# Three z tiles move into the forward sweep, whose exponents are chosen by predicated copy

## The diff under test

Five of the eight z tiles stay in the backward sweep; the last three are cut into 24 steps of 6 products that the forward sweep places between its own products (FILL steps per chunk). The forward sweep's exponents are made four heads at a time, without the mask products: one direction in one PSUM bank, the other in the next, and a predicated copy takes the second into the first on one side of the diagonal; exp is then taken once. The chunk's decayed state product is scaled in PSUM, and the values' products are accumulated onto it there. ScalarE copies the result out, and a GpSimd DMA adds it to the backward result in memory. The diagonal's second direction is worked into the skip weight of each head: phase 4 multiplies the two token factors, sums the products by 16 small matmuls, and stores a weight per token and head. Four instead of five u tiles are split in phase 5, after the sweep instead of in it; phase 6 loads and splits four. The order of the weight stream follows the tiles.

```diff
-SPLIT_EARLY = 5
+SPLIT_EARLY = 4
+BACK_Z = 5
+QUAD = 4
+FILL = (4, 4, 4, 4, 3, 3, 2, 0)
...
+            pe.wait_ge(s["own_in"], len(own_bc[0]) + len(own_bc[1]))
+            for g in range(NGRP):
+                for c0, c1, home in own_bc[g]:
+                    for c in range(c0, c1):
+                        ins = pe.matmul(own_sums[:, g * NC + c:g * NC + c + 1], home[:, (c - c0) * P:(c - c0 + 1) * P],
+                                        k.mean_col[:, :], start=True, stop=True)
+            ins.then_inc(s["own_out"], 1)
...
+            dve.wait_ge(s["silu"], 2 * XS0)
+            for g in range(NGRP):
+                for c0, c1, home in own_bc[g]:
+                    tt(home, v.bc[:, g, c0 * P:c1 * P], v.bc[:, NGRP + g, c0 * P:c1 * P], ALU.mult).then_inc(s["own_in"], 1)
...
-            dve.tensor_copy(v.square[:, 0, :], k.mats[:, IDENT, :]).then_inc(s["chain"], 1)
-            dve.tensor_copy(v.square[:, 1:3, :], v.consts[:, 0:2 * P].rearrange("p (r t) -> p r t", r=2)).then_inc(s["chain"], 1)
+            dve.wait_ge(s["own_out"], 1)
+            for g in range(NGRP):
+                hs = slice(g * HPG, (g + 1) * HPG)
+                rear = slice(SSM_HEADS + g * HPG, SSM_HEADS + (g + 1) * HPG)
+                ch.link(tt(v.own[:, :, hs], dt[:, 0:NC, rear], bc(own_sums[:, g * NC:(g + 1) * NC], 2, HPG), ALU.mult))
+            ch.link(stt(out=v.own[:, :, :], in0=v.own[:, :, :], scalar=1.0 * D_MODEL,
+                        in1=bc(v.rows[:, 64:64 + SSM_HEADS], 1, NC), op0=ALU.mult, op1=ALU.add))
...
             stream_load(sp, k, XBC_END + 4, UZ_END + 4)
             sp.wait_ge(s["z_out"], 16 * KT)
...
+            sp.wait_ge(s["d_out"], 16 * KT)
+            sp.wait_ge(s["st_done"], NC - 1)
+            sp.wait_ge(s["diag_done"], NC - 1)
+            sp.wait_ge(s["z_out"], 16 * KT)
+            for t in range(SPLIT_EARLY):
+                sp.dma_start(raw_u[t], d.u_scr[t, :, :]).then_inc(u_in[t], 16)
...
-            stream_split(pool, k, XBC_END + 2, UZ_END + 2)
+            stream_split(pool, k, XBC_END + 2, UZ_END - 1)
+            pool.wait_ge(s["y_back"], 16 * NC)
+            at = UZ_END - 1
+            for i in range(NC):
+                pool.wait_ge(s["y_ready"], NC + i + 1)
+                pool.dma_start(d.y_tok[i, :, :], y_of[i % 2], accum_op=ALU.add).then_inc(y_out[i % 2], 16)
+                if at < UZ_END + 2 and sum(FILL[:i + 2]) >= KT * (at - 1 - Z0):
+                    stream_split(pool, k, at, at + 1)
+                    at += 1
+            for q in range(2):
+                pool.wait_ge(y_out[q], 16 * NC // 2)
...
-                for q in range(0 if i else 1, 2):
-                    n = XBC_END + 2 * i + q
-                    gemm(pe, k, n, q, n // 2, v.a_hi, v.a_lo)
+                for n in ([u_tile(i)] if i else []) + ([z_tile(i)] if i < BACK_Z else []):
+                    gemm(pe, k, n, n % 2, n // 2, v.a_hi, v.a_lo)
...
-            def exponents(i):
-
-                pe.wait_ge(s["moving_ready"], i + 1)
-                for j in range(EXPS):
-                    g, r, use = j // 2, j % 2, EXPS * i + j
-                    if use >= 2:
-                        pe.wait_ge(s["e_ready"], use - 1)
-                    if i and j == 0:
-                        pe.wait_ge(s["cb_ready"], i)
+            def exponents(i, j):
+
+                pe.wait_ge(s["moving_ready"], QUADS * i + j + 1)
+                if i or j:
+                    pe.wait_ge(s["e_ready"], QUADS * i + j)
+                if i and j == 0:
+                    pe.wait_ge(s["cb_ready"], i)
+                for r in range(2):
                     rows = slice(r * P // 2, (r + 1) * P // 2)
-                    outs = [k.ps[:, 2 * r + b, :].rearrange("p (h t) -> p h t", t=P) for b in range(2)]
-                    for out in outs:
-                        pe.matmul(out, ident_r, bc(masks[r], 1, HPG // 2), start=True, stop=False)
-                    for b, out in enumerate(outs):
-                        at = g * HPG + b * HPG // 2
-                        ins = pe.matmul(out, v.l_rows[rows, here(i)], moving[rows, at:at + HPG // 2, :], start=False, stop=True)
-                    ins.then_inc(s["d_done"], 1)
+                    ins = pe.matmul(direction[r], v.l_rows[rows, here(i)], moving[rows, j * QUAD:(j + 1) * QUAD, :],
+                                    start=True, stop=True)
+                ins.then_inc(s["d_done"], 1)
+
+            def z_steps(count):
+                for _ in range(count):
+                    n, kt = Z0 + z_steps.at // KT, z_steps.at % KT
+                    if kt == 0:
+                        pe.wait_ge(k.w_split, n + 1)
+                        if n == Z0:
+                            pe.wait_ge(k.pair_free[1], u_tile(KT - 2) // 2 + 1)
+                        else:
+                            pe.wait_ge(k.pair_free[(n - 1) % 2], (n - 1) // 2 + 1)
+                    ins = tile_products(pe, k, n % 2, v.a_hi, v.a_lo, both_halves(k, 1), kts=1, at=kt * P, kt0=kt,
+                                        opens=kt == 0, closes=kt == KT - 1)
+                    if kt == KT - 1:
+                        ins.then_inc(k.tile_done, 1)
+                    z_steps.at += 1
+
+            z_steps.at = 0
 
             def products_cb(i):
...
                 for g in range(NGRP):
-                    ins = pe.matmul(k.ps[:, 0, g * P:(g + 1) * P], v.bc[:, g, here(i)], v.bc[:, NGRP + g, here(i)],
+                    ins = pe.matmul(k.ps[:, 1, g * P:(g + 1) * P], v.bc[:, g, here(i)], v.bc[:, NGRP + g, here(i)],
                                     start=True, stop=True)
                 ins.then_inc(s["cb_done"], 1)
+
+            def own_chunk(i, g):
+                pe.wait_ge(s["w_ready"], NGRP * i + g + 1)
+                for h in range(g * HPG, (g + 1) * HPG):
+                    cols = slice(h % HPG * P, (h % HPG + 1) * P)
+                    ins = pe.matmul(Xf[(i + 1) % 2][:, h * HDIM:(h + 1) * HDIM], big[:, i % 2 * NGRP + g, cols],
+                                    v.tok[:, i, VAL + h * HDIM:VAL + (h + 1) * HDIM], start=False, stop=True,
+                                    skip_group_check=True)
+                return ins
 
             def forward(i):
                 y_at, st_at = (i + 1) % 2, i % 2
@@ -2483,27 +2537,33 @@
                 for g in range(NGRP):
                     ins = pe.matmul(X[y_at][:, g, :], v.bc[:, NGRP + g, here(i)], state[:, half_of(g)], start=True, stop=True)
                 ins.then_inc(s["off_done"], 1)
-                pe.wait_ge(s["xw_ready"], back + NC + i + 1)
-                if i:
-                    pe.wait_ge(s["y_ready"], NC + i)
-                for g in range(NGRP):
-                    ins = pe.matmul(X[st_at][:, g, :], v.tok[:, i, g * P:(g + 1) * P], xw[:, half_of(g)], start=True, stop=True)
-                ins.then_inc(s["st_done"], 1)
                 if i + 1 < NC:
-                    exponents(i + 1)
+                    exponents(i + 1, 0)
+                z_steps(FILL[i] > 0)
+                if i + 1 < NC:
+                    pe.wait_ge(s["xw_ready"], back + NC + i + 1)
+                    if i:
+                        pe.wait_ge(s["y_ready"], NC + i)
+                    for g in range(NGRP):
+                        ins = pe.matmul(X[st_at][:, g, :], v.tok[:, i, g * P:(g + 1) * P], xw[:, half_of(g)],
+                                        start=True, stop=True)
+                    ins.then_inc(s["st_done"], 1)
+                    exponents(i + 1, 1)
+                z_steps(FILL[i] > 1)
+                pe.wait_ge(s["fore_ready"], i + 1)
+                own_chunk(i, 0)
+                if i + 1 < NC:
+                    exponents(i + 1, 2)
+                z_steps(FILL[i] > 3)
+                own_chunk(i, 1).then_inc(s["diag_done"], 1)
+                if i + 1 < NC:
+                    exponents(i + 1, 3)
+                    z_steps(FILL[i] > 2)
                     products_cb(i + 1)
-                pe.wait_ge(s["fore_ready"], i + 1)
-                for h in range(SSM_HEADS):
-                    g, cols = h // HPG, slice(h % HPG * P, (h % HPG + 1) * P)
-                    if h % HPG == 0:
-                        pe.wait_ge(s["w_ready"], 2 * i + g + 1)
-                    ins = pe.matmul(Xf[y_at][:, h * HDIM:(h + 1) * HDIM], weights[g][:, cols],
-                                    v.tok[:, i, VAL + h * HDIM:VAL + (h + 1) * HDIM], start=True, stop=True)
...
+            for j in range(QUADS):
+                exponents(0, j)
             products_cb(0)
             for q in range(2):
...
+            def z_out(i, q):
+                n = z_tile(i)
+                act.wait_ge(k.tile_done, n + 1)
+                act.wait_ge(s["z_out"], 16 * i)
+                act.activation(stage[:, :], pair[q], ACT.Silu).then_inc(k.pair_free[n % 2], 1)
+                act.wait_ge(k.pair_free[n % 2], n // 2 + 1)
+                act.dma_start(d.z_scr[i, :, :], stage[:, :]).then_inc(s["z_out"], 16)
...
```

(156 more changed lines are left out.)

78 lines of the change are left out of this document (17 added, 61 removed).

## The computation

```python
z, xbc, dt_raw, u = jnp.split(h @ w_in, IN_SPLITS, axis=-1)
...
acs = jnp.cumsum((dt * a)..., axis=2)                       # per chunk of 128 tokens, 16 heads
decay = jnp.exp(jnp.where(lower, seg, -jnp.inf))            # seg = acs[t] - acs[s]
cb = jnp.einsum('bctgn,bcsgn->bctsg', cc, bc)
y_diag = jnp.einsum('bctgr,bcsgrp->bctgrp', cb * decay, xdt)
st = jnp.einsum(...)                                        # what a chunk adds to the state
y_off = jnp.einsum('bctgn,bcgrpn,bctgr->bctgrp', cc, s_in, jnp.exp(acs))
...
y_f, s_f = ssd_chunked(xs, dt[:, :, 0], a[0], bm, cm, h0_f)
y_b, s_b = ssd_chunked(rev(xs), rev(dt[:, :, 1]), a[1], rev(bm), rev(cm), h0_b)
y = y_f + rev(y_b) + d_skip * xs
y = rmsnorm(y * silu(z)); pm = pool_mixer(u); out = concat([y, pm]) @ w_out
```

## Baseline

| What | before |
|---|---|
| median of 3 runs | 2826.25 us (2820.76 to 2831.7) |
| the profiled execution's own time | 2829.5 us |
| its span in the profile | 2827.7 us, mean granted TensorE clock 0.976 |
| PE busy over the span | 2672.9 us (95%) |
| DVE busy over the span | 1658.7 us (59%) |
| ACT busy over the span | 608.1 us (22%) |
| 1543 to 1657 us (backward sweep, first part): PE, DVE busy | 114.00 and 112.22 of 114 us |
| 1657 to 1722 us (backward sweep, last part): PE, DVE busy | 65.00 and 40.40 of 65 us |
| 1737 to 1860 us (forward sweep and start of phase 6): PE, DVE, ACT busy | 114.78, 103.80 and 76.61 of 123 us |

### Profiler output for the unedited kernel

The page is one execution under the profiler, slowest core; times in us unless marked ns, Lnnn a source line. Parts: engine busy times, 40 slices in busy tenths (PEclk is TensorE's granted clock), DMA queues, the critical chain, the costliest instruction groups (busy, mean ns, idle before and its releaser), DMA issues. The chain is left out here.

```text
span 2827.7 us, 32173 instructions
## 1 busy us (share of the span) xinstructions
PE 2672.9 (95%) x12390; PEld 2146.4 (76%) x12390; DVE 1658.7 (59%) x2219; ACT 608.1 (22%) x871; POOL 988.0 (35%) x515
## 2 busy tenths in 40 slices
PE   8889999999999999987888999989989999999997
PEld 5778777778888888866775776578767888888885
DVE  6887555756556665676747986953475222222247
ACT  4222242311110011133232104632131110001111
POOL 2122225554333343541212432012645333333353
PEclk9999999999999999998999999999989999999998
DMA  3111132223222332221001343241322111111122
GB/s 139 39 51 45 51 142 82 97 82 98 97 89 91 102 96 96 97 101 61 31 30 38 112 127 112 99 177 45 116 93 90 53 45 47 50 52 45 52 69 102
DMA packets 88484, 228.88 MB, mean 81 GB/s; under 512 B 27520, under 2 KB 30720, under 8 KB 88384
## 3 DMA queue, kind: packets, MB, share of 16 engines
q1 hardware_dynamic: 52384, 172.81, 18.3%
q10 hardware_dynamic: 36000, 54.69, 6.1%
HBM read 197.98 MB, written 28.31 MB: 80 GB/s over the span
## 5 line engine op out<-in xcount | busy, mean ns | idle before, releaser
L215 POOL CAST w_hi<-w_raw 128x1024 fp32r<-128x1024 f32 x254 | 289.0, 1138 | 1774.6 <-PE ps L228 1755.8
L224 PE MATMUL ps<-a_hi,w_hi 128*128 128x512 f32 x2080 | 694.7, 402 | 47.3 <-PEq L2942 14.5
L217 POOL TENSOR_TENSOR w_lo<-w_raw,w_hi 128x1024 fp32r<-128x1024 f32 x254 | 696.0, 2740 | 20.3
L226 PE MATMUL ps<-a_lo,w_hi 128*128 128x512 f32 x2080 | 677.9, 393 | 0.0
L228 PE MATMUL ps<-a_hi,w_lo 128*128 128x512 f32 x2080 | 676.7, 393 | 0.0
L224 PEld LDWEIGHTS ps<-a_hi,w_hi 128*128 128x128 f32 x2080 | 391.4, 191 | 151.0 <-issue 58.3
L226 PEld LDWEIGHTS ps<-a_lo,w_hi 128*128 128x128 f32 x2080 | 396.1, 190 | 83.3
L228 PEld LDWEIGHTS ps<-a_hi,w_lo 128*128 128x128 f32 x2080 | 395.3, 190 | 84.3
L226 PE MATMUL ps<-g_b,w_hi 128*128 128x512 f32 x1216 | 412.6, 391 | 0.0
L224 PE MATMUL ps<-g_b,w_hi 128*128 128x512 f32 x1088 | 364.4, 392 | 11.2 <-DVE g_b L1806 11.2
L228 PE MATMUL ps<-g_b,w_lo 128*128 128x512 f32 x1088 | 362.1, 390 | 0.0
(11 more groups left out here) (459 smaller groups left out, 2682.2 us busy)
## 6 DMA issues: line engine op xcount, KB each, us to landing
w_raw<-in_wstream SPq DMA_DIRECT2D x254, 512.0 KB, 3.5
ada_w<-in_ada_w ACTq DMA_DIRECT2D x25, 512.0 KB, 3.5
ada_w_b<-in_ada_w ACTq DMA_DIRECT2D x25, 512.0 KB, 3.5
y_by_token<-y ACTq DMA_DIRECT2D x12, 512.0 KB, 3.3
x_res_b<-in_xT SPq DMA_DIRECT2D x2, 2048.0 KB, 11.2
x_block<-x_res_b SPq DMA_DIRECT2D x16, 256.0 KB, 3.0
z_rows<-ada_w ACTq DMA_DIRECT2D x8, 512.0 KB, 2.9
u_rows<-pad ACTq DMA_DIRECT2D x8, 512.0 KB, 4.2
```

The source lines that it names most:

```text
L215: pool.tensor_copy(k.w_hi[:, s, :], k.w_raw[:, s, :]).then_inc(k.w_high, 1)
L217: pool.tensor_tensor(k.w_lo[:, s, :], k.w_raw[:, s, :], k.w_hi[:, s, :].bitcast(F32), ALU.subtract).then_inc(k.w_split, 1)
L224: pe.matmul(o, w_hi, a_hi[:, c], start=first, stop=False)
L226: pe.matmul(o, w_hi, a_lo[:, c], start=False, stop=False)
```

## On the chip

The kernel needs nearly the same time, 0.43% more.

The changed kernel takes 2837.71 us (median of 20 runs, 2829.59 to 2849.51) against 2826.2 us of the kernel before (20 runs, 2820.76 to 2831.8). The ratio is 1.0043, 95% interval 1.0032 to 1.0054: slower by 11.5 us. The profiled execution took 2837.65 us, its span is 2835.9 us. The profiled execution of the kernel before took 2829.5 us, 3.3 more than its median, so that the two traces differ by 8.2 us and not by 11.5; in which stretch the other 3.3 us lie can't be seen.

The account below looks back on a forecast made before the run. TensorE was taken to bound the backward sweep's end, with VectorE and TensorE nearly full in the forward sweep; 19 us won, 3 + 4 + 8 + 2 + 1 given back, so 2824 us, 8 in 10 between 2808 and 2842.

Parts of the forecast that it names:

- The backward sweep: End of the backward sweep: with three z tiles gone u arrives earlier, VectorE bounds the last two iterations, pooling ends 19 us earlier.
- as long as now: Forward sweep: 21 us of mask products out, 33 us of z steps in; 112 us with few stalls, unchanged.
- The way out of the sweep: After the forward sweep: last z store, four u tiles' loads, splits and last row copy in series, about 8 us lost.
- The start of the sweep: Ahead of the forward sweep: four serial exponent quads, about 9 us against 6, and TensorE perhaps at lower clock, 3 to 5.
- Phase 6's fourth u tile: Phase 6: a fourth u tile is loaded ahead of z, for which VectorE already waits; 2 us lost.
- phase 4's sums: Phase 4: the own-chunk sums cost up to 1 us.
- The way to the other side that it named: Forward sweep: predicated copies twice the estimate or lagging GpSimd write, each chunk stalls 2 to 3 us; kernel ends at 2845.

## Review

### Why the prediction was wrong

The forecast was 2824 us, no clear change with a slight gain; measured were 2837.7, a loss of 11.5 us. That lies inside the range given, 2808 to 2842, in part by luck, as terms that were too large (the start of the forward sweep and phase 6, about 7 us together) hid a part of those that were too small. Point by point:

**The backward sweep, right.** Forecast: the last three iterations lose the z tile's 10.9 us on TensorE, VectorE's own work bounds the last two, 19 us won. Measured: from 207.97 to 190.54 us, 17.4 won. Of the 33 us of products that left, barely more than half came back as time. With all z tiles put back the stretch was 208.06 us again, so the move alone makes this gain.

**The forward sweep "as long as now": the step that failed most.** The forecast added up 112 us of TensorE work over all eight chunks and called that as long as now, while eight chunks at the 13.2 us that it read itself are 106. Its own terms for the change, 21 us of mask products out and 33 us of z steps in, say 12 us more for an engine that it called nearly full, and this difference was left out of the sum. Measured from the first to the eighth chunk: 95.68 us before, 107.35 after, 11.7 more, where the forecast's terms for these seven chunks (four of 15.5, two of 14, one of 13) give 103. TensorE was busy for 77.6 of 81 us in this sweep before the change, and a step costs it 1.36 us. The z tiles were moved from one full sweep into another. The 4 us beyond the forecast's own terms are mostly ScalarE's taking out of two z tiles in the sweep, about 2 us each, with a table load of 1.28 us on either side, for which TensorE's next step waits. The Trainium skill's "ScalarE: Activation LUTs", What ACT_TABLE_LOAD costs, gives about 1283 ns for such a load; the trace agrees, with 1.28 us. A drain of about 1380 ns, which the same section adds to every switch, does not show here: the activation starts 0.01 us after its load ends (1836.84 and 1.28, then 1838.13).

**The way out of the sweep, right in kind, too small.** Forecast: the last z store, u loads, splits and row copy in series, 8 us. Measured: 12.3 us more (11.99 to 24.31, from the eighth chunk's scaling to phase 6's first split). Left out was what a waiting TensorE costs: idle for 8.39 us, it then ran the pool products at about half clock for the first 5 us. With all u loads freed from the z store and the last rows copied after two splits, the stretch was 15.9 us and the kernel 2833.06 us, 4.7 less than the changed kernel.

**The start of the sweep, too large.** Forecast: 3 us for four quads in series and 4 for the clock. Measured: 1.6 in all. Both effects are there (TensorE busy for 3.2 of 12 us, clock 0.50, a state product of 3.62 instead of 1.88 us), but the start before the change had waits of its own: VectorE waited 5.78 and 1.52 us in it for ScalarE's exp. And no z tile runs ahead of the first quads now: with all z tiles put back the start took 17.65 us, 3.9 more than before the change, so that is what the new form costs where a z tile still runs ahead of it.

**Phase 6's fourth u tile and phase 4's sums.** Forecast: 2 and 1 us. Measured: VectorE's wait for z is 5.79 us where it was 5.57, so nothing is seen of the first; phase 4 ended 2.4 us later, but the same event varied by 3 us between seven traces of the new phase 4.

**The way to the other side that it named.** The forecast gave 2845 us for predicated copies twice as dear as estimated, or a lagging row store, with a stall of 2 to 3 us in every chunk. A copy took 0.70 us against 0.65 estimated, and the chunks with four steps have no idle time unless a z tile is taken out in them; the time came out on this side by the sizes of the main sum.

**The main cause** of the measured loss: what the shorter backward sweep gives, 17.4 us, is outweighed by the forward sweep, 11.7 us longer because TensorE was already nearly full there, and by the way out of it, 12.3 us longer because the last z tile's store now stands ahead of the u loads. With 1.6 us at the start that makes 8.2 us between the two traces; the other 3.3 us of the 11.5 between the medians are not located.

For the way out this is shown by four kernels. The one that frees the loads has 15.9 us instead of 24.3 (and 4.7 us less in the median, though the intervals just overlap). Three that keep the order of waits but have the last z store long done when the sweep ends have 15.3 to 15.5 us. The 3.3 to 3.9 us that are left over the kernel before come with loads and splits that stand behind the sweep instead of in it, which no run took apart.

For the forward sweep the price of a step is seen in one and the same chunk of three kernels. The fourth took 15.41 us with four z steps, 14.02 with three (eight of the steps placed ahead of the sweep) and 13.48 with two steps of unread products (all z tiles in the backward sweep), against 13.23 for a chunk before the change. So the fourth step costs its full time on TensorE, 1.4 us, and the third 0.5, since with two steps TensorE waits 0.79 us for a copy; and the relief of VectorE, busy for 58 of 90 us instead of 75 of 81, buys nothing.

Taking all the steps away does not give the time back: with all eight z tiles backward the kernel took 2856.12 us, 29.6 more than the kernel before. The new form of the forward sweep, alone, leaves TensorE waiting three times a chunk for one set of banks, the granted clock falls to 0.70, and a chunk takes 17.05 us. With 84 products that nobody reads put where z steps had stood, the clock was 0.98, a chunk took 13.5 us and the kernel 2841.47. So the forecast also missed this: the z steps are what keeps the new sweep at full clock. Whether the sweep without steps but at full clock would be shorter than before stays open. With two unread steps a chunk it took 96.5 us against 95.68, and TensorE still waited 0.79 us a chunk for the last quad's copy, so that less work on TensorE alone need not make it shorter.

### What to carry to other kernels

Before moving work into a stage, read the busy time of the engine that does it in that stage: here TensorE was busy for 96% of it and took the fourth step of a chunk at its full price of 1.4 us, however much VectorE was relieved. Add up the same stretch for the kernel before, by the same terms, before calling a sum "as long as now". Follow the last item of moved work to the end of the stage, because its store and whatever reuses its buffer come last. And count waits of TensorE twice: taking products out of a stage that has waits for other engines can lower its clock and lengthen the stage, as it did here (117.6 us instead of 107.35).

### What the runs showed of the hardware

Removing products made the forward sweep longer and adding useless ones made it shorter: with 144 fewer it ran at a clock of 0.70 and took 117.6 us instead of 1.00 and 107.35, and with 84 unread ones added to that it ran at 0.98 and took 96.5 us. No wait of TensorE for another engine was longer than 1.64 us in the stretch at 0.70.

A z store of 512 KB landed 4.4 us after its issue with one accumulating row store beside it. It took 8.2 us in the kernel whose first three u loads start to be issued 4.2 us ahead of it, with two of them, that row store and the next one in flight beside it for a part of the time.
